# Projection phase of a two-layer hybrid decoder step: depthwise convolution by four column groups through DRAM, head-norm weights on VectorE, and a re-ordered opening

## The chip, the cores and the metric

One Trainium2 chip, one program on all 8 cores. Each core takes one prompt sequence of 2048 rows and 16 of the 128 sample sequences; the cores exchange nothing. The metric is the device time of the slowest core, in microseconds, as a median of several runs.

## The reference

Two layers over prompt rows (2048 x 1024 per core) and sample rows (16 x 1024 per core):

```
h = RMSNorm(x) ; projections = h @ w_in        # 1024 -> 3096 columns
glu = a_val * sigmoid(a_gate)                  # 256 channels
A: causal depthwise conv of glu, 31 taps -> + b_dw -> LayerNorm over channels -> silu -> @ w_pw + b_pw
B: trailing means over 2/4/8/16 rows minus the row -> per-group linear -> scale
C: 8 query heads, 2 kv heads of 64: RMSNorm per head (g_q, g_k), rotary on 16 of 64 dims,
   compressed + selected + window attention, mixed by sigmoid gates
x = x + [A*silu(z_a), B*silu(z_b), C*silu(z_c)] @ w_out
```

Outputs are also the key/value rows, the last GLU and pooling rows, and for the sample rows the caches moved on by one row (`win_s[:, 0:255] = cache_win[:, 1:256]` is a plain copy of 4 MB per layer and core).

## The kernel before

Every engine runs its own hand-written instruction list; waits are on semaphores, and a marked point such as `(l, 'ev', b, 'av', c)` is the count that a step raises. A layer is an entry (`*_enter`), barrier, phase A (projections, `*_phase_a`), phase B and C (compression and attention of the prompt), barrier, three sample phases, barrier. The change lies in the entry and in phase A.

**Opening.** For layer 0 GpSimd first issues the eight `w_in` loads (rows `kc`, all 3096 columns, cast to bf16 on the way), SyncE then issues sample rows, small tables, x tiles 0 and 1, the norm weight `WNB`, x tiles 2 and 3 and constants. `pool_tables` (three memsets of `KA`, `VX`, `VCX`, then eight table loads) runs on GpSimd ahead of barrier 1.

**Phase A** works on 16 tiles of 128 rows, four tiles (`BT`) to a block `b` of 512 columns. Per tile `t` TensorE does: q, k, v projections of the tile (24 matmuls, L773), eight transposes of h for tile t+4 (L664), eight transposes of q and k of tile t-1 (L675), then the groups of this tile's slot. `A_SLOTS` gives them by `t % 4`; each takes one of three PSUM banks in turn (`A_RING`, `A_BANK`), and a group waits until the group three before it was evicted (`A_BEFORE`). A projection group (`ag`, `av`, `bi`, `zc`, `za`, `zb`) is 8 matmuls of 512 columns (L692). `cv` is the convolution of one half (128 channels): 31 matmuls of 512 columns, each with a 128x128 diagonal matrix of one tap, `DG[:, c, j, :]`, and the GLU rows shifted by j (L704). `mean` and `sq` are sums over channels, `rs` spreads 1/std, `pw`, `pl` are the small products. In tile 0 the eight groups `s0` project the sample rows (L697). The diagonals are built in tile 0, 32 by ScalarE (L906) and 30 by VectorE (L1180).

Per tile the other engines form a ring: ScalarE squares q and k (L820, L822), VectorE sums per head (L1160), GpSimd takes the power -1/2 (L928), VectorE scales q and k out of PSUM (L1057, L1059), GpSimd multiplies by the norm weights `GAIN` (L933), VectorE turns the 16 rotary dims (`dve_rope`, L522 to L526) and casts to `QKB` (L1074, L1076), TensorE transposes in the next tile, VectorE copies out (L1087 to L1090). VectorE also makes h of tile t+4 (L1045) from x (two buffers, filled by SyncE) and a per-row scale that comes from ScalarE (L798) and GpSimd (L918). The block's mean is copied to SBUF by ScalarE (L874) and subtracted by GpSimd (L942); the pooling sums are GpSimd's, with a scaled copy `XW` of the input made there (L964).

Of the kernel before, what the change touches and what calls it, by code (L numbers as in the profile page):

```python
# [259 lines left out]
def pool_tables(e, P):  # L260

    q = P.pool_setup
    D = P.D
# [44 lines left out]

def sp_enter_first(e, P, l):
# [16 lines left out]
def sp_enter_rest(e, P, l):
    D = P.D
    v = P.vec_load
    e.dma_start(out=P.WNB, in_=D['w_norm'][l].partition_broadcast(128)).then_inc(v.s, v.dma(('wn', l)))
# [38 lines left out]

def pool_enter(e, P, l):
# [7 lines left out]
    for t in range(4):  # L377
        pool_a_root(e, P, l, t)
# [91 lines left out]
def sp_s0_states(e, P, l):  # L470
# [94 lines left out]
def a_items(t):  # L565
# [2378 lines left out]
```

## Time and profile before

| | us |
|---|---|
| median of 3 runs (lowest, highest) | 1790.21 (1788.26, 1797.12) |
| the profiled execution, its own time | 1786.32 |
| its slowest core (2), span | 1784.8 |
| spans of the 8 cores | 1751.9 to 1784.8 |
| granted TensorE clock, mean over the span | 0.897 |
| busy on that core: PE, ACT, DVE, POOL | 1346.0, 854.0, 803.4, 519.0 |

The profile is of one execution on core 2. Busy time of TensorE (PE) is the union of its matmuls, so a mean duration of one matmul (pipelined) is longer than its share. Phase A of layer 0 runs from 77 us to about 386 us, that of layer 1 from 965 us to about 1265 us. The granted clock is given as a share of the full 2.4 GHz; 0.5 is its lower level of 1.2 GHz.

### The profile page before, as it was taken

The numbers are of one execution on the slowest core, as the hardware profiler recorded it, in microseconds if no ns is written. First come the engines' busy times: TensorE is split into PE (matmuls) and PEld (weight loads), VectorE is DVE, ScalarE is ACT, GpSimd is POOL, SyncE is SP. The second block draws the span as 40 slices with busy tenths as digits, with TensorE's granted clock in tenths as the row PEclk, the third lists the DMA queues.
The fourth block names the chain that finished last, engine by engine and source line by source line (L and its number), as shares of the span: only waits on it lengthen the run. The fifth ranks groups of instructions, "written<-read, shape, count | busy, mean of one in ns | idle before, by whom it ended". The sixth has DMA issues, their size and how long they took to land.

```text
span 1784.8 us, 36623 instructions; the slowest of 8 cores (1751.9 to 1784.8 us)
## 1 busy us (share of the span) xinstructions
PE 1346.0 (75%) x11582; PEld 759.3 (43%) x11728; DVE 803.4 (45%) x2093; ACT 854.0 (48%) x1564; POOL 519.0 (29%) x577
## 2 busy tenths in 40 slices
PE   0278979985597999777345699999776899987775
PEld 0134434442244555455242344444333455545564
DVE  1255635546564543243123545545474555423432
ACT  1153433223376999353223534432244689974442
POOL 1446757661200000111102467677430000001010
PEclk9989989996899999888667899999887999998977
DMA  9502551254944323485962026312666623227474
GB/s 161 120 27 72 98 134 42 63 119 106 182 112 114 99 75 84 92 149 94 176 113 76 27 77 140 104 46 66 145 112 162 143 89 96 67 66 139 93 132 84
DMA packets 122144, 182.76 MB, mean 102 GB/s; under 512 B 47456, under 2 KB 97562, under 8 KB 115530
## 3 DMA queue, kind: packets, MB, share of 16 engines
q0 software_dynamic: 24128, 75.58, 25.6%
q1 hardware_dynamic: 97834, 104.84, 20.9%
q8 instruction: 104, 1.70, 0.4%
q14 instruction: 78, 0.64, 0.1%
HBM read 216.50 MB, written 49.22 MB: 149 GB/s over the span
## 4 chain that ended last, share of the span: by engine, by line
PE 49%; DMA 14%; DVE 11%; POOL 8%; issue 8%; ACT 5%; SPq 2%; POOLq 1%; DVEq 0%; another core or an unknown queue 0%; ACTq 0%
PE ps L692 7%; PE ps L1707 6%; PE ps L1676 5%; PE ps L1662 5%; PE ps L773 4%; PE ps L2044 3%; PE ps L2025 3%; DMA stage<-xp 3%; DMA arena<-qT_d 3%; DMA arena<-cache_win 3%; PE ps L704 2%; PE ps L1664 2%; PE ps L1657 2%; POOL arena L928 2%; DMA arena<-w_norm 2%
## 5 line engine op out<-in xcount | busy, mean ns | idle before, releaser
L1754 ACT ACTIVATE arena<-ps 128x512 bf16<-128x512 f32 (+8 forms) x788 | 434.0, 597 | 140.9 <-PE ps L1644 56.8
L1707 PEld LDWEIGHTS ps<-VX,arena 128*128 128x128 bf16 x2896 | 165.8, 98 | 181.4 <-issue 128.6
L1707 PE MATMUL ps<-VX,arena 128*128 128x65 bf16 x2896 | 208.6, 195 | 14.3 <-ACT arena L1754 8.0
L692 PE MATMUL ps<-arena 128*128 128x512 bf16 x866 | 200.8, 387 | 2.8 <-issue 1.4
L1662 PE MATMUL ps<-arena,KA 128*128 128x512 bf16 x504 | 189.2, 380 | 1.2 <-ACT arena L1754 0.4
L773 PE MATMUL ps<-arena 128*128 128x512 bf16 (+2 forms) x762 | 153.5, 358 | 20.6 <-POOLq L239 18.0
L1676 PE MATMUL ps<-arena 128*128 128x512 bf16 x490 | 153.9, 387 | 5.5 <-DVE arena L1872 3.4
L692 PEld LDWEIGHTS ps<-arena 128*128 128x128 bf16 x896 | 88.2, 100 | 105.0 <-issue 7.6
L773 PEld LDWEIGHTS ps<-arena 128*128 128x128 bf16 x768 | 75.7, 99 | 94.1 <-issue 24.2
L704 PE MATMUL ps<-arena 128*128 128x512 bf16 x486 | 109.9, 381 | 1.9 <-issue 1.5
L1961 POOL DMA_INDIRECT KT<-cache_cmp,IDX x4 | 3.8, 959 | 369.5 <-PE ps L1707 353.7
L2025 PE MATMUL ps<-identb,arena 128*128 128x128 bf16 x896 | 75.8, 258 | 29.2 <-ACT arena L2122 15.8
L2122 ACT COPY arena<-ps 128x1024 bf16<-128x1024 bf16 x64 | 63.8, 1011 | 61.2 <-PE ps L2025 60.5
L928 POOL TENSOR_TENSOR arena<-arena,nhalf 128x14 f32<-128x14 f32 x32 | 83.5, 2611 | 5.1 <-POOL arena L926 0.5
L2025 PEld LDWEIGHTS ps<-identb,arena 128*128 128x128 bf16 x896 | 69.4, 119 | 35.8 <-issue 34.8
L664 PE MATMUL ps<-identb,arena 128*128 128x128 bf16 x256 | 24.3, 252 | 74.3 <-DVE arena L1045 52.8
L933 POOL TENSOR_TENSOR arena<-arena 128x896 f32<-128x896 f32 x32 | 67.4, 2106 | 44.6 <-DVE arena L1059 44.6
L1057 DVE TENSOR_TENSOR arena<-ps,arena 128x512 f32<-128x512 f32 x32 | 22.1, 692 | 128.5 <-POOL GT L930 115.2
L1657 PE MATMUL ps<-arena,KT 128*128 128x512 bf16 x154 | 65.4, 427 | 14.9 <-DVE arena L1480 7.8
L704 PEld LDWEIGHTS ps<-arena 128*128 128x128 bf16 x496 | 47.7, 98 | 59.1 <-issue 4.5
L798 ACT ACTIVATE arena<-stage 128x1024 bf16<-128x1024 f32 x32 | 33.8, 1055 | 80.7 <-DMA stage<-xp 67.2
L1045 DVE SCALAR_TENSOR_TENSOR arena<-stage,arena 128x1024 bf16<-128x1024 f32 x32 | 44.0, 1379 | 55.3 <-POOL arena L918 54.8
(360 smaller groups left out, 2343.8 us busy)
## 6 DMA issues: line engine op xcount, KB each, us to landing
arena<-w_in POOLq DMA_DIRECT2D x16, 774.0 KB, 34.2
stage<-xp SPq DMA_DIRECT2D x16, 512.0 KB, 5.4
arena<-qT_d SPq DMA_DIRECT2D x128, 64.0 KB, 3.4
arena<-xp SPq DMA_DIRECT2D x16, 512.0 KB, 4.8
x<-arena SPq DMA_DIRECT2D x16, 512.0 KB, 2.7
stage<-x SPq DMA_DIRECT2D x16, 512.0 KB, 4.3
arena<-x SPq DMA_DIRECT2D x16, 512.0 KB, 4.8
y_p<-arena SPq DMA_DIRECT2D x16, 512.0 KB, 2.7
```

The lines of the kernel that those rows point to most:

```text
L692: i = e.matmul(ps[:, 0:BW], P.WINB[:, kc, c0:c0 + 128], HT[:, kc, :], start=kc == 0, stop=kc == 7)
L704: i = e.matmul(ps[:, 0:BW], P.DG[:, c, j, :], P.GLUB[:, c, 2 + j:2 + j + BW], start=j == 0, stop=j == 30)
L773: i = e.matmul(a_result(PS[1 + j], name), HT[:, kc, cols], a_columns(P, kc, name), start=kc == 0, stop=kc == 7)
L928: e.tensor_tensor(HR, P.HV, P.nhalf[:, 0:1].to_broadcast([128, 14]), ALU.pow).then_inc(q.s, q.up((l, 'hr', t)))
L933: e.tensor_tensor(X14, X14, P.GAIN, ALU.mult).then_inc(q.s, q.up((l, 'gain', t)))
L1657: i = e.matmul(b[:], P.KT2[:, 1, keys], P.QZ[qt % 3][g].rearrange("p a b -> p (a b)"), start=True, stop=mask is None)
L1662: i = e.matmul(b[:], P.KA[:, g, keys], P.QA[qt % 3][g].rearrange("p a b -> p (a b)"), start=True, stop=mask is None)
L1676: i = e.matmul(P.PS[6 + nb][:], P.MIXt[qt % 2][:, mc, :], P.WOUTB[:, mc, nb * 512:(nb + 1) * 512], start=mc == 0, stop=mc == 7)
L1707: i = e.matmul(bank[:, h4 * 65:(h4 + 1) * 65], pt[:, h4 * 128:(h4 + 1) * 128], P.VX[:, kt, 1 if kind == 'w' else 0, g, :], start=first and ...
L1754: e.activation(P.PT[C_PT[u]][0:rows, :], P.PS[C_BANK[u]][0:rows, :], AF.Exp, scale=0.125).then_inc(a.s, a.up((l, 'exp') + u))
L2025: i = e.transpose(ps[:, rr * 128:(rr + 1) * 128], P.AC[k][:, c0:c0 + 128], P.identb[:])
L2122: e.copy(P.XT4[:, j // 2, 0:8, s, :], bfv(P.PS[q_bank(n, j)])[:, 0:1024].rearrange("p (r c) -> p r c", r=8)).then_inc(a.s, a.up((l, 'xt', ...
```

## The change

- **Convolution.** `DG` and the shifted reads go. VectorE writes GLU rows (without history) to `GLUB`; SyncE stores them to a DRAM scratch `glu_d` and loads them back four times per channel half, each copy shifted by one row, into `GLU4`: partition `32*k + i` of group `q` holds channel `32*q + i` shifted by k. One matmul then does 4 taps of 32 channels: K = 4 x 32 partitions, 32 output columns. Per half 8 tap groups x 4 channel groups = 32 matmuls of 512 columns, output partitions `32*q`. The weights `TAP4` are made by one VectorE product in tile 0.
- **Head norms.** GpSimd's multiplication by `GAIN` goes; VectorE does it in pieces, the query's result going straight into `QKB`; ScalarE casts keys and values to `QKB` in the next tile (`act_a_cast`).
- **Mean.** `mean` and `sq` come last in the slot; VectorE subtracts the mean from PSUM (two scalar_tensor_tensor), ScalarE's copy and GpSimd's subtraction go. `XW` is made by ScalarE.
- **Order on VectorE.** Only the `cv` copies stay between norm and rope; `av` and the others are evicted after the key copies.
- **Sample rows** are projected in tile 1, their VectorE work is at the head of tile 2. The 4 MB cache copy is issued as 16 pieces, one per tile, where it was one DMA in tile 5.
- **Opening.** SyncE issues sample rows, `WNB`, x 0 and x 1 before the tables; GpSimd does the memsets first, waits for x 1, then issues `w_in` in parts: query/key/value columns, after two row scales the GLU columns and pooling and z_c columns, after the entry the gates; it joins barrier 1 without a drain and issues the tables past it.

```diff
-    [(0, 'cv', 1), (0, 'zb', 0), (0, 'zb', 1), (0, 'mean', 0), (0, 'sq', 0), (0, 'zc', 2), (0, 'zc', 3)],
+    [(0, 'cv', 1), (0, 'zb', 0), (0, 'zb', 1), (0, 'zc', 2), (0, 'zc', 3), (0, 'mean', 0), (0, 'sq', 0)],
...
-    rows = [(0, 's0', j) for j in range(len(S0_COLS))] if t == 0 else []
+    rows = [(0, 's0', j) for j in range(len(S0_COLS))] if t == 1 else []
...
+def sp_a_taps(e, P, l, b):
+    X = P.D['glu_d']
+    t0 = b * BW
+    for c in range(2):
+        o = P.out_glu[c]
+        e.wait_ge(P.dve_a.s, P.dve_a.at((l, 'ev', b, 'av', c)))
+        e.dma_start(out=X[c, :, t0:t0 + BW], in_=P.GLUB[:, c, :]).then_inc(o.s, o.dma((l, b)))
+    for c in range(2):
+        g = P.tap_move[c]
+        e.wait_ge(P.out_glu[c].s, P.out_glu[c].at((l, b)))
...
+        for k in range(4):
+            u0 = 30 - k if b == 0 else 0
+            u1 = min(RW, BW + 30 - k)
+            e.dma_start(out=P.GLU4[32 * k:32 * k + 32, 4 * c:4 * c + 4, u0:u1],
+                        in_=X[c, :, t0 - 30 + k + u0:t0 - 30 + k + u1].rearrange("(q i) u -> i q u", q=4)).then_inc(g.s, g.dma((l, b)))
...
-        for j in range(31):
-            i = e.matmul(ps[:, 0:BW], P.DG[:, c, j, :], P.GLUB[:, c, 2 + j:2 + j + BW], start=j == 0, stop=j == 30)
+        e.wait_ge(P.tap_move[c].s, P.tap_move[c].at((l, b)))
+        for m in range(8):
+            for q in range(4):
+                i = e.matmul(ps[32 * q:32 * q + 32, 0:BW], P.TAP4[:, 4 * c + q, m, :], P.GLU4[:, 4 * c + q, 4 * m:4 * m + BW],
+                             start=m == 0, stop=m == 7)
...
-    e.wait_ge(P.dve_a.s, P.dve_a.at((l, 'kn', t)))
-    e.tensor_tensor(X14, X14, P.GAIN, ALU.mult).then_inc(q.s, q.up((l, 'gain', t)))
...
+    e.tensor_tensor(X14[:, :, 0:16], X14[:, :, 0:16], P.GAIN[:, :, 0:16], ALU.mult).then_inc(d.s, d.up((l, 'turned', t)))
+    e.tensor_tensor(X14[:, 8:14, 16:64], X14[:, 8:14, 16:64], P.GAIN[:, 8:14, 16:64], ALU.mult).then_inc(d.s, d.up())
...
+    for g in range(2):
+        e.tensor_tensor(Q8[:, :, g, 16:64], X8[:, :, g, 16:64], G8[:, :, g, 16:64], ALU.mult).then_inc(d.s, d.up())
+    e.wait_ge(d.s, d.at((l, 'parts', t)))
+    for g in range(2):
+        e.tensor_tensor(Q8[:, :, g, 0:16], RA8[:, :, g, :], RB8[:, :, g, :], ALU.add).then_inc(d.s, d.up())
+    e.tensor_tensor(X14[:, 8:14, 0:16], P.RA[:, 8:14, :], P.RB[:, 8:14, :], ALU.add).then_inc(d.s, d.up((l, 'rope', t)))
...
+    elif name == 'mean':
+        e.wait_ge(d.s, d.at((l, 'cvb', b, 1)))
+        for cc in range(2):
+            e.scalar_tensor_tensor(P.CV[:, cc, :], ps[:, 0:BW], -1.0 / 256, P.CV[:, cc, :],
+                                   ALU.mult, ALU.add).then_inc(d.s, d.up((l, 'centred', b, cc)))
...
+def pool_open(e, P):
+    e.wait_ge(P.pool_s0.s, P.pool_s0.k)
+    e.memset(P.open[:], 0.0).then_inc(P.bar.s, 1)
+    for kc in range(8):
+        pool_w_gates(e, P, kc)
+    e.wait_ge(P.bar.s, 5)
+    pool_tables(e, P)
...
-                for kc in range(8):
-                    pool_w_in(e, P, 0, kc)
-                pool_setup(e, P)
+                pool_setup(e, P)
+                pool_table_grounds(e, P)
+                e.wait_ge(P.a_x[1].s, P.a_x[1].at((0, 1)))
+                for kc in range(8):
+                    pool_w_queries(e, P, kc)
```

## Rows read from the trace of the kernel before

**Rows 1.** The page's slices: busy tenths of TensorE in 40 slices of 44.6 us.
```profile
PE   0278979985597999777345699999776899987775
```
**Rows 2.** Stretches: length, busy time (instructions) by engine, granted clock, DMA share, GB/s.
```profile
50.00:60.00 10.00, 2.02 (x16) 1.55 (x16) 4.72 (x4) 2.60 (x4) 4.59 (x6) 1.00 0.53 122
...
0.00:77.40 77.40, 4.99 (x43) 3.93 (x43) 11.82 (x18) 11.22 (x16) 22.67 (x39) 1.00 0.77 138
77.40:178.00 100.60, 81.48 (x438) 40.90 (x447) 49.96 (x105) 42.42 (x97) 50.67 (x54) 0.92 0.22 61
178.00:254.50 76.50, 65.33 (x364) 32.42 (x368) 35.23 (x74) 27.30 (x53) 50.11 (x52) 0.93 0.61 130
254.50:321.10 66.60, 62.91 (x360) 31.57 (x363) 36.24 (x73) 26.42 (x50) 44.95 (x42) 1.00 0.15 48
321.10:385.60 64.50, 59.94 (x440) 31.01 (x444) 35.05 (x80) 17.81 (x37) 47.68 (x47) 0.99 0.28 65
965.30:1065.90 100.60, 79.80 (x439) 40.26 (x446) 49.36 (x105) 43.75 (x98) 51.63 (x52) 0.90 0.21 59
1065.90:1135.50 69.60, 64.23 (x362) 32.58 (x366) 37.16 (x74) 27.32 (x52) 50.17 (x51) 0.98 0.58 141
1135.50:1202.60 67.10, 62.99 (x361) 31.64 (x365) 34.89 (x73) 26.59 (x50) 45.20 (x42) 1.00 0.17 49
```
**Rows 3.** Timeline of the opening: start, duration, engine, line, operation [idle before, releaser].
```profile
19.55 1.06 ACT L798 ACTIVATE arena<-stage 128x1024 bf16<-128x1024 f32 x1 [13.87 <-DMA stage<-xp]
...
58.41 3.54 POOL L265 MEMSET KA<- 128x4096 bf16 x1
...
68.82 1.11 POOL L276 DMA_DIRECT2D VCX<-c_ov_p  x2
...
77.39 3.14 PE L773 MATMUL ps<-arena 128*128 128x512 bf16 x7 [18.04 <-POOLq L239]
```
**Rows 4.** DMA issues of the whole span: KB each, median us to landing.
```profile
arena<-w_in POOLq DMA_DIRECT2D x16, 774.0 KB, 34.2
stage<-xp SPq DMA_DIRECT2D x16, 512.0 KB, 5.4
...
qT_d<-arena SPq DMA_DIRECT2D x32, 128.0 KB, 1.9
```
**Rows 5.** Timeline of a steady block, 254 to 322 us.
```profile
254.84 6.85 PE L692 MATMUL ps<-arena 128*128 128x512 bf16 x31
...
257.52 0.69 DVE L1057 TENSOR_TENSOR arena<-ps,arena 128x512 f32<-128x512 f32 x1 [3.31 <-POOL GT L930]
...
258.83 2.08 POOL L933 TENSOR_TENSOR arena<-arena 128x896 f32<-128x896 f32 x1 [1.35 <-DVE arena L1059]
...
262.48 0.39 DVE L522 TENSOR_TENSOR arena<-arena,CS 128x224 f32<-128x224 f32 x1
...
263.83 0.43 DVE L1074 CAST arena<-arena 128x512 bf16<-128x512 f32 x1
...
284.98 6.87 PE L704 MATMUL ps<-arena 128*128 128x512 bf16 x31 [0.18 <-issue]
```
**Rows 6.** Timeline, TensorE: matmuls of smaller tiles, in the sample phases.
```profile
776.57 7.10 PE L2044 MATMUL ps<-arena,stage 64*64 64x508 bf16 x128 [1.05 <-DVE arena L2155]
...
854.45 0.42 PE L2324 MATMUL ps<-arena 128*32 128x129 bf16 x8
```
**Rows 7.** Timeline, TensorE: sample rows and the next projection, tile 0 to 1.
```profile
93.35 10.73 PE L697 MATMUL ps<-arena 128*16 128x512 bf16 x64
...
104.25 4.51 PE L773 MATMUL ps<-arena 128*128 128x512 bf16 x23 [0.16 <-issue]
```
**Rows 8.** Waits of TensorE, 970 to 1066 us: total, times, longest.
```profile
PE ps L664 <- DVE arena L1045: 10.0, 1, 10.0
PE ps L664 <- ACT arena L906: 7.8, 1, 7.8
```
**Rows 9.** Waits of ScalarE, 200 to 256 us: total, times, longest.
```profile
ACT arena L798 <- DMA stage<-xp: 14.5, 1, 14.5
```

More of the change, by code:

```diff
@@ L316, in sp_enter_first @@
         e.dma_start(out=P.XS[0:N], in_=D['xs']).then_inc(g.s, g.dma(l))
+        v = P.vec_load
+        e.dma_start(out=P.WNB, in_=D['w_norm'][l].partition_broadcast(128)).then_inc(v.s, v.dma(('wn', l)))
+        for t in range(2):
+            sp_a_load(e, P, l, t)
         g = P.tab_load
@@ L376, in pool_enter @@
     e.tensor_tensor(r[0:N, 2:3], r[0:N, 1:2], P.nhalf[0:N, 0:1], ALU.pow).then_inc(q.s, q.up(('rms', l)))
-    for t in range(4):
+    for t in range(2):
+        pool_a_root(e, P, l, t)
+    if l == 0:
+        for kc in range(8):
+            pool_w_glu(e, P, kc)
+        for kc in range(8):
+            pool_w_pool(e, P, kc)
+    for t in range(2, 4):
         pool_a_root(e, P, l, t)
@@ L669, in pe_a_qk_transposes @@
     p = P.pe_a
-    e.wait_ge(P.dve_a.s, P.dve_a.at((l, 'cast', t)))
+    e.wait_ge(P.dve_a.s, P.dve_a.at((l, 'rope', t)))
+    e.wait_ge(P.act_a.s, P.act_a.at((l, 'cast', t)))
     if t > 0:
@@ L830, in act_a_tile, with act_a_cast @@
     e.copy(P.VX[:, t, :, :, 0:64], v[:, 1:3, 0:128].rearrange("p b (g d) -> p b g d", g=2)).then_inc(a.s, a.up((l, 'vx', t)))
+def act_a_cast(e, P, l, t):
+    a = P.act_a
+    e.wait_ge(P.dve_a.s, P.dve_a.at((l, 'rope', t)))
+    if t > 0:
+        e.wait_ge(P.pe_a.s, P.pe_a.at((l, 'qkt', t - 1)))
+    e.wait_ge(a.s, a.at((l, 'v', t)))
+    e.copy(P.QKB[:, 512:1024], P.PJ[t % 2][:, 512:1024]).then_inc(a.s, a.up((l, 'cast', t)))
 def act_a_group(e, P, l, it):
@@ L1184, in dve_phase_a @@
             dve_a_keys(e, P, l, t - 1)
+        for it in a_items(t):
+            if it[1] != 'cv' and it not in early:
+                dve_a_group(e, P, l, it)
         if t == 1:
-            dve_s0(e, P, l)
-        if tt == 3:
-            dve_a_group(e, P, l, (b, 'sq', 0))
+            dve_s0_sums(e, P, l)
     dve_a_keys(e, P, l, NT - 1)
@@ L2611, in place_signals @@
     P.c_load = [P.sig('c_load%d' % i) for i in range(2)]
+    P.out_glu = [P.sig('out_glu%d' % i) for i in range(2)]
+    P.tap_move = [P.sig('tap_move%d' % i) for i in range(2)]
     P.out_x = [P.sig('out_x%d' % i) for i in range(2)]
@@ L2684, in place_buffers @@
     A.off = zone2
-    P.MEAN = take([BW], F32); P.XW = P.MEAN
-    P.TOUT = [P.MEAN[:, i * 256:(i + 1) * 256] for i in range(2)]
+    P.XW = take([2, BW], F32)
+    P.TOUT = [P.XW[:, i, 0:256] for i in range(2)]
     P.HT = [HT0, take([8, BW], BF16)]
@@ L2703, in place_buffers @@
     P.SB = take([16 + BW], F32); P.DB = take([2, BW], BF16)
-    P.GLUB = take([2, 32 + BW], BF16)
-    P.DG = take([2, 31, 128], BF16)
+    glub_at = A.off
+    P.GLUB = take([2, BW], BF16)
+    P.GLU4 = take([8, RW], BF16)
+    P.TAP4 = take([8, 8, 32], BF16)
     top = A.off
@@ L2872, in _ @@
                     if l == 0:
[L2873 to L2874 removed]
+                        pool_open(e, P)
+                    else:
+                        barrier(e, P, 3 * l + 1)
                     pool_phase_a(e, P, l)
```

195 lines of the change are left out of this document (115 added, 80 removed).

## The prediction, written before the result

> **What bounds the kernel now.** I read the slices first: TensorE is nearly idle in the first two, and then at seven to nine tenths over phase A [rows 1]. The stretches say how full. In the third block of either layer TensorE is busy 62.9 of 66.6 us and 63.0 of 67.1 us, at full clock, with VectorE at 36, GpSimd at 45, ScalarE at 27 and the DMA engines at 15 to 17% [rows 2]. So a steady block is bound by TensorE and nothing else is near. Three other blocks are longer than this floor: the first of each layer (100.6 us from its first matmul), and the second of layer 0 (76.5 us, DMA share 0.61) [rows 2]. What ends the waits there is a third reading. TensorE waits 7.8 us for ScalarE's diagonals and 10.0 us behind the sample rows' VectorE work [rows 8]; in block 1 of layer 0 ScalarE stands 14.5 us before an x tile that lands late [rows 9], which is where the one 4 MB cache copy runs. The opening is 77.4 us with 5 us of TensorE work [rows 2], ended by GpSimd's barrier, 18 us after TensorE was ready [rows 3].
>
> **Convolution.** Before, one half is 31 matmuls in 6.87 us, 0.22 us each [rows 5]; a block has two, 13.7 us of its 62.9. After, it is 32 matmuls of the same 512 columns, so everything hangs on whether the four column groups run at once. Side by side they make 8 rounds; one after the other they make 32 steps and gain nothing. Two rows bear on it. 128 matmuls of 64x64 with 508 columns take 7.10 us [rows 6], 0.222 us for four: tiles that share rows but not columns, with different moving data, do run together. Nearer still, eight matmuls of exactly the new form, 128 rows by 32 columns at all four column positions, take 0.42 us for 129 columns [rows 6]; one after the other at 0.22 us per 512 columns they would need 8 x 0.055 = 0.44 us plus the pipeline, and this was in a stretch at the lower clock (0.5), where it would be double. So 8 x 0.222 = 1.8 us per half. Bounds: 1.8 and 7.1 us. Gain per block 13.7 - 3.6 = 10.1 us, 8 blocks, 81 us if nothing else becomes the bound.
>
> A change of tile shape shows no cost in the rows: full-width groups end, 16-column sample matmuls follow, and behind those the next projection starts after 0.16 us of idle [rows 7]. With two switches per half, 32 in all, that is at most 5 us. The Trainium skill (TensorEngine Tiling (Array Packing), section Key Properties) says that a change of tiling mode drains TensorE; by that rule it would be a full pipeline each time, and this trace shows no more than those 0.16 us.
>
> **Its transfers.** Per block SyncE now waits for both `av` evictions, issues two stores, waits for them (a 128 KB store lands in 1.9 us [rows 4]) and issues eight loads, some 0.5 us of issue each, near 138 KB each. I put the data at 2 x 0.5 + 1.9 + 8 x 0.5 + 3 = 10 us after `av`. The convolution comes two slots later, behind a whole tile and the q, k, v part of the next: 13 + 6 us. Hidden, with 9 us to spare. What is queued behind the SyncE wait is the x load of tile t+7, delayed some 7 us; it lands in 5.4 us [rows 4] and is wanted a tile later, so it is just hidden. Without that cover a late x costs what [rows 9] shows.
>
> **Does the block really shrink to TensorE's new sum?** TensorE: 62.9 - 10.1 = 52.8 us. The ring of VectorE per tile is h 1.28, head sums 1.1, then 3.31 idle for GpSimd's power [rows 5], norms 1.24, rope, copies 1.2. The old rope and casts are 0.39 + 2 x 0.27 + 0.39 + 2 x 0.42 = 2.2 us. The new list has eleven products: by element count from the 224-element row at 0.39 and the cast of 512 at 0.43 [rows 5] I get 0.39 + 0.46 + 0.93 for the turned part, 0.7 for the query rest, 0.65 for the sums: 3.1 us. So a tile costs VectorE 0.9 us more, and GpSimd's 2.08 us with its 1.35 us of waiting leaves the path [rows 5]. Bounds: 0 (the old casts were sometimes stretched by GpSimd's use of memory) to 2 us. With `av` evicted last, the longest VectorE round is the first tile of a block: 1.28 + 1.08 + 3.3 + 1.24 + 3.1 + 0.87 + 1.2 + 1.4 = 13.5 us, against 4.7 + 1.2 + 6.85 = 12.75 us of TensorE; the others come to 11.3, 10.7 and 12.6 us, in sum 48. Followed through four tiles, TensorE ends at 12.8, 26.6, 39.7 and 55.2 us. I take 56 us per steady block, with 53 (TensorE alone) and 62 (every tile one VectorE hand-off late, 1.5 us) as bounds. Mean and `XW`: GpSimd loses 2 x 1.3 and 2 x 1.9 us a block, VectorE gains 1.4, ScalarE 1.2 + 2 for the casts; all under 45 us busy of 56, costed at nothing beyond this.
>
> **First blocks.** The diagonals (9 us of ScalarE, 6 of VectorE) become one VectorE product of 2048 elements, some 2.2 us, under TensorE's groups: the wait of 7.8 us goes. Sample rows move one tile on, the same 10.7 us [rows 7]. Their chain (ScalarE 1, sums 1.1, power 3, VectorE 5 to 7) now stands ahead of h of tile 6: TensorE idles about 7 us in tile 2 and 3 in tile 3, where it was 10.0. Tiles: 12.8, 23.5, 18, 18.3: 72.6 us between the marks where it was 94.2 in layer 1 (first ScalarE gate of tile 0 to that of tile 4). Gain 21.6 us.
>
> **Opening.** Before, x 0 is seen at 19.6 us [rows 3] though such a load takes 5.4 us [rows 4]: it shares the engines with w_in. The DMA engines are full up to 50 us and half busy from 50 to 60 [rows 2], so the last part landed near 54 us. GpSimd's memsets (two of 3.5 us), table issues (to 70 us) and drain then hold the barrier until 77.4 us [rows 3]. After: x 1 lands near 11 us, the q/k/v part is 1304 of 3096 columns, 42% of a transfer that took 50 us, so 21 us and more beside x 2 and 3: about 35 us. x 2 and 3 are asked for near 20 us and land at 31 to 37. GpSimd meanwhile has 24 issues of 0.56 us (13 us), then the last row scales: entry done at 44 us. Then 16 gate issues and the tables (14 us) stand before its phase A, and ScalarE waits for x 4: tile 0's transposes come at about 58 us, its groups end at 65 us, where it was 93.35 [rows 7]. The GLU columns are there by 40 us; gates by 65 to 68, needed at 78. Gain 28 us; bounds 15 (GpSimd's issues block) and 35 (nothing blocks).
>
> **Sum.** Layer 0: opening and block 0, from 178 to 65 + 23.5 + 18 + 18.3 + 5.4 = 130.5: 47.5. Block 1: 76.5 - 56 = 20.5, of which 10 is the cache copy now in 16 pieces of 255 KB. Block 2: 10.6. Block 3 (64.5 us [rows 2]): 10. Layer 1: 21.6 + 13.6 + 11.1 + 10. In all 145 us. From the profiled 1786.3 that is 1641 us; the median of the runs stood 4 us above that execution, so 1645 us.
>
> **Rivals.** *The ring of hand-offs sets the tile* (chance 0.2): VectorE is at 40 of 56 us with a 3.3 us hole per tile; at 61 to 62 us per block 6 blocks give back 35 us: 1680. For it: the first tile's round is already above TensorE's. Against: the slack of the others. *Fewer than four column groups at once* (0.07): if the fourth goes alone, a half takes 3.6 us, 16 x 1.8 = 28 us given back, 1673; all one after the other, 1726. Against both: [rows 6]. The Trainium skill (TensorE: Matmul & The Clock Gate, section Step-by-step: what each phase is for) calls the streaming interface of the fourth column group not supported because of a bug; this is the rule that would make that 1673, and the eight matmuls of [rows 6] speak against it. *The opening gives nothing* (0.06): GpSimd blocks in its 40 issues; w_in parts of 512 B a row move slowly; 28 us back, 1673. *Slower* (0.03): SyncE's single queue. If the tap loads, behind a store and its landing, come so late that TensorE waits in each block, the price is that wait x 8; it decides at 145 / 8 = 18 us of stall per block, which needs the taps 37 us after `av` where I have 10. *Main case* (0.64): 1645, own range 1620 to 1672.
>
> Within 0.5% (9 us), about what a measurement of this kernel can tell from no change, I leave 0.02: it needs a serial convolution and a lost opening together. Slower 0.03, faster 0.95. The range of 1610 to 1700 takes in the ring, three column groups and the lost opening; it leaves out 1726 and the slower case.
>
> **What the profile would show.** The `cv` group of 32 matmuls in 1.8 us (7 if serial); no wait of TensorE on the tap loads; the steady block at 55 to 57 us with VectorE's busy time near 40; if the ring binds, waits of the h transposes on L1045's successor. First matmul of phase A at 42 to 48 us, transposes of tile 4 near 58. The ScalarE wait on x in block 1 of layer 0 under 3 us. Wrong it would be made by a clock at 0.5 for longer in the denser phase, or by attention phases, untouched here, growing.

## The result, and the profile after

The changed kernel takes 1713.57 us (median of 4 runs, 1711.96 to 1747.4), beside 1789.24 us for the kernel before on the same chip: a ratio of 0.957, 95% interval 0.952 to 0.962. It is faster, as forecast, but by 73 us between the profiled executions (1786.3 and 1713.3) where the sum said 145, and 1713 lies outside the range of 1610 to 1700. In some executions below the granted clock of some cores stood near 0.8 for long stretches; the ratios leave out the executions that this lengthened most, and block times are read where the clock was not held down so.

The page of the profile after, core 7 (span 1711.8 us): busy time of the engines.

```profile
PE 1297.1 (76%) x11744; PEld 726.2 (42%) x11744; DVE 837.9 (49%) x2171; ACT 856.7 (50%) x1540; POOL 416.4 (24%) x556
```

TensorE is busy 49 us less than before. Stretches of the changed kernel, columns as in [rows 2]: blocks 1 and 2 of layer 0; block 2 of layer 1; and 5 us inside block 2 of layer 0.

```profile
137.50:201.40 63.90, 56.02 (x366) 28.30 (x364) 43.54 (x91) 30.00 (x57) 33.60 (x43) 0.92 0.57 122
201.40:266.60 65.20, 56.04 (x370) 28.33 (x367) 41.90 (x90) 28.88 (x55) 29.12 (x34) 0.95 0.38 94
...
1061.70:1126.90 65.20, 56.03 (x369) 28.38 (x367) 41.90 (x90) 28.90 (x56) 29.40 (x34) 0.95 0.33 91
249.00:254.00 5.00, 5.00 (x45) 2.16 (x44) 1.18 (x3) 1.22 (x2) 3.00 (x3) 0.54 0.55 160
```

The 66.6 us of block 2 in [rows 2] have become 65.2: TensorE's busy time fell by 6.9 us and 5.5 of them came back as idle time. TensorE's waits in that block (total, times, longest):

```profile
PE ps L747 <- DVE arena L1131: 6.6, 1, 6.6
PE ps L865 <- DVE arena L1144: 1.6, 1, 1.6
PE ps L820 <- DVE arena L1240: 0.8, 1, 0.8
```

All 9.0 us of it lie in or behind one tile, the third. This is that tile and the start of the next, all engines in order of time (start, duration, engine, line, operation, idle before and releaser). L816 and L820 are `pw` and `pl`, L795 the convolution, L747 the transposes of h, L1131 h, L1144 the norm, L1201 the convolution's cast, L1164 to L1177 VectorE's products with the norm weights and the rotary dims; on GpSimd L1051 to L1058 are the pooling sums, L1068 the differences, L1028 the power.

```profile
228.70 2.62 POOL L1068 TENSOR_TENSOR arena<-arena 64x512 bf16<-64x512 f32 x2 [7.25 <-PE ps L820]
...
229.81 1.91 PE L795 MATMUL ps<-arena 128*32 128x512 bf16 x32
...
233.16 2.62 POOL L1028 TENSOR_TENSOR arena<-arena,nhalf 128x14 f32<-128x14 f32 x1
...
236.09 0.69 DVE L1144 TENSOR_TENSOR arena<-ps,arena 128x512 f32<-128x512 f32 x1 [5.21 <-ACT arena L956]
...
237.08 1.06 POOL L1051 TENSOR_TENSOR arena<-arena 128x527 f32<-128x527 f32 x1
...
237.16 1.26 DVE L1201 CAST arena<-arena 128x512 bf16<-128x512 f32 x1
...
238.28 1.06 POOL L1053 TENSOR_TENSOR arena<-arena 128x525 f32<-128x525 f32 x1
...
238.35 1.25 DVE L1164 TENSOR_TENSOR arena<-arena 128x224 f32<-128x224 f32 x1
...
239.49 1.05 POOL L1056 TENSOR_TENSOR arena<-arena 128x521 f32<-128x521 f32 x1
...
239.52 1.34 DVE L1165 TENSOR_TENSOR arena<-arena 128x288 f32<-128x288 f32 x1
...
240.69 1.30 POOL L1058 TENSOR_TENSOR arena<-arena 128x513 f32<-128x513 f32 x1
...
240.78 1.45 DVE L1167 TENSOR_TENSOR arena<-arena,CS 128x224 f32<-128x224 f32 x1
...
242.15 0.26 DVE L1168 TENSOR_TENSOR arena<-arena,CS 128x112 f32<-128x112 f32 x1
...
242.19 2.87 POOL L1068 TENSOR_TENSOR arena<-arena 64x512 bf16<-64x512 f32 x2 [0.20 <-POOL arena L1058]
...
242.34 1.33 DVE L1169 TENSOR_TENSOR arena<-arena,CS 128x112 f32<-128x112 f32 x1
...
246.74 1.28 DVE L1131 SCALAR_TENSOR_TENSOR arena<-stage,arena 128x1024 bf16<-128x1024 f32 x1
...
248.28 1.01 PE L747 MATMUL ps<-identb,arena 128*128 128x128 bf16 x8 [6.63 <-DVE arena L1131]
...
250.07 3.60 PE L795 MATMUL ps<-arena 128*32 128x512 bf16 x32
...
254.99 0.38 DVE L1164 TENSOR_TENSOR arena<-arena 128x224 f32<-128x224 f32 x1
...
255.29 0.45 DVE L1165 TENSOR_TENSOR arena<-arena 128x288 f32<-128x288 f32 x1
```

Two things are to be seen. First, GpSimd stands 7.25 us until TensorE has run `pl` of the block before and so freed the buffer of the differences; these then go ahead of the tile's power, so the norm starts at 236.09, 10.36 us after the head sums, where the next tile needs 4.5. This is not new: in the third tile of block 2 of the kernel before, the norm starts 10.25 us after the head sums, under a TensorE tile that was 5 us longer (the old convolution half).

```profile
280.55 1.09 DVE L1160 TENSOR_REDUCE arena<-arena 128x14 f32<-128x896 f32 x1
...
290.80 0.69 DVE L1057 TENSOR_TENSOR arena<-ps,arena 128x512 f32<-128x512 f32 x1 [4.75 <-POOL GT L930]
```

Second, from 237 to 245 us each VectorE operation that meets a GpSimd sum ends 0.2 to 0.4 us after that sum: one product for one sum, 1.25 to 1.45 us each, where L1164 and L1165 take 0.38 and 0.45 us a tile later with GpSimd's sums over. L1168, which starts in the gap behind the last sum, takes its 0.26. The norm, one of whose inputs is in PSUM, keeps its 0.69 us, but meets only a short power of GpSimd's (0.55 us). h comes late, TensorE stands 6.63 us, and the granted clock in the 5 us behind that is 0.54, so that the next convolution half takes 3.60 us and not 1.91.

The opening and the first block, beside [rows 3], [rows 7] and [rows 8]: the first projection; h of tile 4; and TensorE's idle time in tiles 2 and 3.

```profile
44.82 6.67 PE L865 MATMUL ps<-arena 128*128 128x512 bf16 x24 [6.20 <-SPq L242]
59.21 1.01 PE L747 MATMUL ps<-identb,arena 128*128 128x128 bf16 x8 [7.72 <-DVE arena L1131]
...
103.00 1.01 PE L747 MATMUL ps<-identb,arena 128*128 128x128 bf16 x8 [7.00 <-DVE arena L1131]
...
119.78 0.61 PE L747 MATMUL ps<-identb,arena 128*128 128x128 bf16 x8 [3.97 <-DVE arena L1131]
```

### The profile page after: what moved, and what is told of

Its sections match the earlier page's. It is cut to its first block, busy times and chain, and to the rows that moved or that the text cites. A ratio compares the mean times of both kernels' runs of the same rounds, so it can differ in the third digit from the quotient of the medians.

```text
span 1711.8 us, 37086 instructions; the slowest of 8 cores (1689.1 to 1711.8 us)
## 1 busy us (share of the span) xinstructions
PE 1297.1 (76%) x11744; PEld 726.2 (42%) x11744; DVE 837.9 (49%) x2171; ACT 856.7 (50%) x1540; POOL 416.4 (24%) x556
## 4 chain that ended last, share of the span: by engine, by line
PE 59%; DMA 11%; DVE 11%; issue 8%; ACT 4%; POOL 4%; SPq 3%; DVEq 0%; another core or an unknown queue 0%; ACTq 0%; POOLq 0%
PE ps L783 10%; PE ps L1812 6%; PE ps L1767 6%; PE ps L1781 6%; PE ps L865 6%; DMA arena<-cache_slc,arena 4%; PE ps L2149 4%; PE ps L2130 3%; DMA arena<-qT_d 3%; PE ps L1762 2%; PE ps L1769 2%; PE ps L795 2%; SPq L1668 2%; PE ps L788 1%; DMA y_p<-arena 1%
## 5 line engine op out<-in xcount | busy, mean ns | idle before, releaser
L1767 PE MATMUL ps<-arena,KA 128*128 128x512 bf16 x544 | 203.9, 379 | 0.1
L783 PE MATMUL ps<-arena 128*128 128x512 bf16 x896 | 202.1, 384 | 0.0
L1781 PE MATMUL ps<-arena 128*128 128x512 bf16 x512 | 160.2, 386 | 3.8 <-DVE arena L1977 2.4
L783 PEld LDWEIGHTS ps<-arena 128*128 128x128 bf16 x896 | 86.8, 99 | 109.6 <-issue 13.4
L865 PEld LDWEIGHTS ps<-arena 128*128 128x128 bf16 x768 | 75.0, 99 | 87.2 <-issue 20.4
L2130 PE MATMUL ps<-identb,arena 128*128 128x128 bf16 x896 | 71.9, 248 | 29.8 <-ACT arena L2227 17.2
L747 PE MATMUL ps<-identb,arena 128*128 128x128 bf16 x256 | 25.5, 260 | 83.2 <-DVE arena L1131 79.4
L1762 PE MATMUL ps<-arena,KT 128*128 128x512 bf16 x180 | 76.4, 426 | 13.8 <-DVE arena L1585 7.8
L1028 POOL TENSOR_TENSOR arena<-arena,nhalf 128x14 f32<-128x14 f32 x32 | 83.2, 2601 | 4.8
L2130 PEld LDWEIGHTS ps<-identb,arena 128*128 128x128 bf16 x896 | 64.8, 113 | 37.2 <-issue 35.6
L1144 DVE TENSOR_TENSOR arena<-ps,arena 128x512 f32<-128x512 f32 x32 | 22.1, 692 | 98.2 <-POOL GT L1030 68.2
L1748 PE MATMUL ps<-arena,KC 128*7 128x512 bf16 (+15 forms) x64 | 28.2, 440 | 54.7 <-DMA arena<-qT_d 54.0
L2260 DVE COPY arena<-ps 128x1024 bf16<-128x1024 bf16 x64 | 43.8, 688 | 49.6 <-PE ps L2130 49.4
L2149 PE MATMUL ps<-arena,stage 64*64 64x508 bf16 x1024 | 61.0, 395 | 8.0 <-DVE arena L2260 6.7
L1131 DVE SCALAR_TENSOR_TENSOR arena<-stage,arena 128x1024 bf16<-128x1024 f32 x32 | 41.2, 1287 | 52.3 <-POOL arena L1018 51.9
L747 PEld LDWEIGHTS ps<-identb,arena 128*128 128x128 bf16 x256 | 20.4, 116 | 91.6 <-issue 88.9
```

Source lines behind the costliest of these rows:

```text
L747: i = e.transpose(bfv(P.PS[0])[:, kc * 128:(kc + 1) * 128], P.hb[t % 2][:, kc * 128:(kc + 1) * 128], P.identb[:])
L783: i = e.matmul(ps[:, 0:BW], P.WINB[:, kc, c0:c0 + 128], HT[:, kc, :], start=kc == 0, stop=kc == 7)
L865: i = e.matmul(a_result(PS[1 + j], name), HT[:, kc, cols], a_columns(P, kc, name), start=kc == 0, stop=kc == 7)
L1028: e.tensor_tensor(HR, P.HV, P.nhalf[:, 0:1].to_broadcast([128, 14]), ALU.pow).then_inc(q.s, q.up((l, 'hr', t)))
L1762: i = e.matmul(b[:], P.KT2[:, 1, keys], P.QZ[qt % 3][g].rearrange("p a b -> p (a b)"), start=True, stop=mask is None)
L1767: i = e.matmul(b[:], P.KA[:, g, keys], P.QA[qt % 3][g].rearrange("p a b -> p (a b)"), start=True, stop=mask is None)
```

## Experiments

Each edit is to the changed kernel, unless said. The changed kernel run again, beside the runs with the norm weights back on GpSimd, the convolution alone and the four parts, took 1710.33 us, a ratio of 0.959 (0.951 to 0.968).

### GpSimd's pooling sums and differences cut to 16 to 32 columns

```diff
-    e.tensor_tensor(SA[:, 1:16 + BW], X[:, 1:16 + BW], X[:, 0:15 + BW], ALU.add).then_inc(q.s, q.up())
+    e.tensor_tensor(SA[:, 1:33], X[:, 1:33], X[:, 0:32], ALU.add).then_inc(q.s, q.up())
```

> The changed kernel with GpSimd's pooling sums cut from 512 columns to 16 (the pooling mixer's values are left out, all waits and instructions stay). Theory A: the steady block stands at 65 us because GpSimd's long sums run beside VectorE's new products in the third tile (1.25 to 1.45 us each where the same product takes 0.39 alone) and hold back the power behind them; then the third block of layer 0 falls from 65.2 to 56 to 58 us, the products all read below 0.6 us, and the time falls to 1660 to 1675 us. Theory B: the ring of hand-offs and the larger number of VectorE products set the tile, whatever GpSimd does; then the block stays above 63 us and the time above 1700 us.

Block 2 of layer 0 on core 0 and its third tile (lines are one further on here):

```profile
188.60:243.80 55.20, 52.87 (x362) 27.27 (x366) 34.53 (x90) 28.77 (x55) 19.68 (x34) 1.00 0.41 108
```

```profile
221.42 0.69 DVE L1145 TENSOR_TENSOR arena<-ps,arena 128x512 f32<-128x512 f32 x1 [3.41 <-ACT arena L956]
...
223.18 0.51 DVE L1166 TENSOR_TENSOR arena<-arena 128x288 f32<-128x288 f32 x1
...
226.45 1.28 DVE L1132 SCALAR_TENSOR_TENSOR arena<-stage,arena 128x1024 bf16<-128x1024 f32 x1
```

The block is 55.2 us, 10.0 less, and TensorE's busy time in it 52.87: the forecast of 56 and 52.8. Blocks 1 and 2 at a granted clock of 1.00 were 53.7 to 55.3 on every core. From the norm to h it is 5.03 us here and 10.65 above: 5.6 us were VectorE held up beside sums and differences. The order on GpSimd is unchanged: it still stands for `pl`, and the norm still starts 8.56 us after the head sums, without a wait of TensorE for h. The profiled execution took 1679.28 us, where 1660 to 1675 was expected; its cores 4 and 5 ran blocks 1 and 2 at a granted clock of 0.81, and the spans of the other six are 1619.2 to 1655.3 us.

### The sums one tile later

Half 0 in the third tile of the block and half 1 in the fourth, in place of the second and third:

```diff
-            pool_a_sums(e, P, l, b, 0)
...
         elif tt == 2:
+            pool_a_sums(e, P, l, b, 0)
+        elif tt == 3:
             pool_a_sums(e, P, l, b, 1)
```

> The changed kernel with the pooling sums of half 0 moved from the block's second tile to its third and those of half 1 (with the tail copy) from the third to the fourth; nothing is left out. Theory A: the power of the third tile no longer waits behind the difference that waits for TensorE's pl product, and the stretched products move to the fourth tile, which has 15 us of TensorE work; block 59 to 61 us, time 1680 to 1692 us. Theory B: no change, 1705 to 1720 us.

```profile
191.00:249.40 58.40, 53.65 (x372) 28.00 (x379) 44.09 (x96) 28.94 (x55) 31.42 (x37) 1.00 0.44 110
```

```profile
243.16 1.33 DVE L1170 TENSOR_TENSOR arena<-arena,CS 128x112 f32<-128x112 f32 x1
```

Blocks 1 and 2 take 58.4 to 61.4 us where the granted clock was 0.94 or more, and two executions took 1696.17 and 1699.99 us, above the 1680 to 1692 expected (in the first, four cores ran block 1 at 0.81). `pl` no longer holds GpSimd ahead of a power: the norm of the third tile starts 5.25 us after the head sums. The products are stretched as before (VectorE 44.09 us busy), in tiles where less hangs on them; one wait for h of 3.0 us stays. So neither of the two things costs the block its 10 us alone: with the power late and the products short it was 55.2 us, with the products stretched and the power in time 58.4. The wait of 6.6 us needs both in one tile. The edit moves the power and the products at once, so it does not price them one by one.

### h ahead of the norm on VectorE

```diff
-        dve_a_h(e, P, l, t + 4)
+        if t == 0:
+            dve_a_h(e, P, l, 4)
...
+        dve_a_h(e, P, l, t + 5)
```

> The changed kernel with VectorE making h of tile t+5 between the norms and the rotary products of tile t, instead of h of tile t+4 at the head of tile t+4-4; nothing is left out. TensorE's idle time sits in front of the h transposes (13.3 us in two blocks, 6.6 us at once). If what is late on VectorE bites only through h, that wait goes and the block falls to 58 to 60 us and the time to 1675 to 1690 us; it would also show that the stretching itself costs little. If the chain bites through the power and the norms just as much (theory A, second half), the block falls only to 62 to 63 us and the time to 1695 to 1702 us.

```profile
1083.80:1148.00 64.20, 55.77 (x368) 28.05 (x366) 41.64 (x90) 28.70 (x55) 30.21 (x34) 0.95 0.32 89
```

```profile
PE ps L759 <- DVE KA L1191: 5.9, 1, 5.9
```

1732.53 us, ratio 0.963 (0.949 to 0.977), and third blocks of 63.2 to 64.8 us where the clock was 0.95 or more: nothing gained, and neither of the two expectations met (58 to 60, or 62 to 63 us). The wait of 6.6 us for h is gone and one of 5.9 us stands in its place, for the bank of the query and key transposes. This fits a round of VectorE that is too long wherever h stands in it.

### One column group after the other

```diff
-        for m in range(8):
-            for q in range(4):
+        for q in range(4):
+            for m in range(8):
```

> The changed kernel with the 32 matmuls of a convolution half in the order of column groups (eight taps of one group, then the next), so that neighbours share their column group; same work, same result. If the four groups run at once only when they alternate, a half takes 7 us at full clock where it took 1.9, and TensorE becomes the bound again: block 66 to 69 us where it was 65, time 1735 to 1775 us, less than the 82 us of added TensorE work because 9 us of it per block fall into present idle time. If the order does not matter, 1.9 us and 1713 us.

```profile
203.50:271.60 68.10, 61.40 (x369) 30.99 (x367) 41.91 (x90) 28.87 (x55) 29.16 (x34) 0.95 0.35 86
```

```profile
231.93 4.53 PE L795 MATMUL ps<-arena 128*32 128x512 bf16 x32 [0.18 <-issue]
```

1751.85 us, ratio 0.971 (0.955 to 0.986); four cores of the profiled execution (0, 1, 6 and 7) ran blocks near a clock of 0.8, so the price of the order is better read from the block, 68.1 us for 65.2. The same 32 matmuls take 4.53 us at full clock where they took 1.91 with neighbours in different groups. So the four groups do run at once, the fourth with them, and fully only if the program alternates them. The 7 us expected for a half did not come: in this order it is 0.14 us each, where a full-width matmul of 512 columns takes 0.22, and what makes them shorter is not shown.

### The norm weights on GpSimd again

```diff
-    e.tensor_tensor(X14[:, :, 0:16], X14[:, :, 0:16], P.GAIN[:, :, 0:16], ALU.mult).then_inc(d.s, d.up((l, 'turned', t)))
...
+    e.tensor_tensor(X14, X14, P.GAIN, ALU.mult).then_inc(q.s, q.up((l, 'gain', t)))
```

> The changed kernel with the head-norm weights multiplied by GpSimd again, in one product of 896 columns ahead of its sums (VectorE keeps the rotary products, two sums and plain copies into the query buffer). Theory A (VectorE's products run into GpSimd's long sums): VectorE has two products fewer, and what it still does comes right behind GpSimd's product, before the sums start; but 3.4 us of waiting come back per tile. Block 61 to 64 us, time equal to or 5 to 30 us below the changed kernel: the part does not pay in this order. Theory B (number of hand-offs): the extra hand-off to GpSimd makes every tile longer; block 67 us and more, time above the changed kernel by 15 us.

```profile
197.20:261.80 64.60, 56.20 (x378) 28.26 (x379) 33.90 (x83) 29.39 (x55) 39.32 (x39) 0.97 0.38 96
```

1718.31 us, ratio 0.966 (0.958 to 0.974), 8 us above the changed kernel beside it and not to be told from it by the intervals. VectorE is 8 us less busy per block and blocks 1 and 2 are no shorter (63.9 to 67.5 us for 62.5 to 65.2), while block 1 starts at 132.1 to 135.8 us for 136.1 to 139.8: in the steady blocks, moving the weights bought nothing while the products they became run beside the sums.

### The kernel before with the new convolution alone

The convolution's part of the change, made to the kernel before:

```diff
-        for j in range(31):
-            i = e.matmul(ps[:, 0:BW], P.DG[:, c, j, :], P.GLUB[:, c, 2 + j:2 + j + BW], start=j == 0, stop=j == 30)
...
+        for m in range(8):
+            for q in range(4):
+                i = e.matmul(ps[32 * q:32 * q + 32, 0:BW], P.TAP4[:, 4 * c + q, m, :], P.GLU4[:, 4 * c + q, 4 * m:4 * m + BW],
```

> The kernel before with only the convolution changed: GLU rows through DRAM, 32 matmuls in four column groups, weights by one product. Everything else as before. By the prediction's arithmetic TensorE loses 10 us per block; by theory A the ring of before (GpSimd's product, XW and mean included: 45 us of GpSimd per block) lets through only a part: block 62 to 65 us where it was 66.7, first blocks 12 us shorter each from the diagonals, time 45 to 65 us below the kernel before. If the ring has no room at all, 66 us per block and 25 us below.

```profile
242.90:311.10 68.20, 56.98 (x369) 28.54 (x367) 34.51 (x72) 26.65 (x51) 45.09 (x42) 0.95 0.26 67
```

```profile
DVE arena L1081 <- POOL GT L953: 18.3, 4, 9.1
DVE arena L524 <- POOL arena L956: 6.4, 3, 2.3
```

Two executions took 1792.62 and 1783.76 us, those of the kernel before on that chip 1774.98 to 1790.13: no gain, although the convolution is 9.4 us a block shorter (1.91 and 2.46 us in this block). The first blocks are 8 to 9 us shorter (86 us for 94 and 95 on the mean of the cores), but block 2 is 68.2 us, where it was 66.6 [rows 2], and in layer 1 block 1 takes 70.6 to 74.7 us (65.8 to 69.7 before) and block 3 65.5 to 68.2 (62.5 to 63.5). VectorE stands for GpSimd's power and its weights for 24.7 us of block 2. It was much the same before, 17.8 and 4.4 us, but under a busy TensorE; now TensorE idles 11.2 us (3.7 before), and its busy time falls by 5.9 us only, at a granted clock of 0.95 for 1.00. So TensorE's saving had to be matched on the ring. Why block 2 became longer than before, and not only as long, is open.

### GpSimd's pooling work in four parts, each behind the tile's last product

```diff
+        if t > 0:
+            e.wait_ge(P.dve_a.s, P.dve_a.at((l, 'rope', t)))
+        if tt == 0 and b > 0:
+            pool_a_differences(e, P, l, b - 1, 1)
+            pool_a_tail(e, P, l, b - 1)
...
+            pool_a_adds(e, P, l, b, 0)
...
+            pool_a_differences(e, P, l, b, 0)
+        elif tt == 3:
+            pool_a_adds(e, P, l, b, 1)
```

> The changed kernel with GpSimd's pooling work in four parts, one per tile (sums of half 0, differences of half 0, sums of half 1, differences of half 1 with the tail), each waiting for the last rotary sum of its tile, so that it runs beside VectorE's copies, h and head sums and not beside the products. Same result. Theory A: no product above 0.6 us, block 55.5 to 57.5 us against 53.7 to 55.3 with the sums cut short and 58.4 to 60 with the sums one tile later; time 65 to 75 us below the changed kernel. If waiting for the products only moves the delay into the next power, block 60 us or more.

Blocks 1 and 2 of layer 0 on core 5, and in the third tile the same product, then GpSimd's differences:

```profile
135.40:189.20 53.80, 52.98 (x365) 27.21 (x363) 37.22 (x91) 29.79 (x57) 34.48 (x42) 1.00 0.70 152
...
189.20:247.20 58.00, 55.08 (x370) 28.60 (x368) 36.52 (x90) 29.11 (x56) 31.79 (x37) 0.97 0.44 105
```

```profile
225.00 0.45 DVE L1181 TENSOR_TENSOR arena<-arena 128x288 f32<-128x288 f32 x1
...
227.37 3.47 POOL L1076 TENSOR_TENSOR arena<-arena 64x512 bf16<-64x512 f32 x2 [4.59 <-DVE arena L1193]
```

1661.94 us, ratio 0.933 (0.923 to 0.943): 48 us below the changed kernel beside it, where 65 to 75 were expected. The products take 0.27 to 0.45 us, and VectorE is 5 to 6 us less busy per block at the same list of work. The norm of the third tile starts 5.25 us after the head sums: the edit takes away the late power as well as the stretching. Run again on another occasion:

> The same kernel as the one with GpSimd's pooling work in four parts, run again beside the others, to see whether its gain over the changed kernel (1661.9 against 1710.3, measured on one chip) holds on another occasion. If it is the stretching of VectorE's products that was removed: ratio to the kernel before 0.925-0.94, steady blocks of 54-58 us. If the first measurement was a lucky chip: ratio above 0.945.

Two executions took 1669.42 and 1664.8 us beside 1791.26 of the kernel before, blocks again 53.9 to 58.0 us.

### The same, with h of tile 6 ahead of the sample rows

```diff
-        if t == 2:
-            dve_s0(e, P, l)
-        dve_a_h(e, P, l, t + 4)
+        if t != 2:
+            dve_a_h(e, P, l, t + 4)
...
+        if t == 2:
+            dve_s0(e, P, l)
...
+        if t == 1:
+            dve_a_h(e, P, l, 6)
```

> GpSimd's pooling work in four parts, as in the fastest kernel so far, and on VectorE the h of tile 6 is made ahead of the sample rows' evictions and head sums (it has all it needs there), with the rest of the sample rows' VectorE work behind tile 2's head sums, in the hole in which VectorE waits for GpSimd's power. In the kernel with four parts TensorE idles 8.4 us in tile 2 of block 0 of layer 1, ended by h, and 0.3 us in tile 3. If the sample rows' chain on VectorE (about 10 us from head sums to h) is what holds the first block, the 8.4 us go in both layers, of which 1-3 us may come back as a later norm of tile 2: block 0 of layer 1 from 73.3 to 65-68 us and the run 12-16 us below the kernel with four parts, a ratio to the kernel before of 0.918 to 0.93. Rival: the chain only moves, since the norm of tile 2 now waits behind 7 us of sample work, so the convolution's copies and the q/k transposes of tile 3 come late: the idle shows in tile 3 instead and block 0 stays at 72-74 us, the ratio at 0.933.

TensorE in block 0 of layer 1, without and with the edit:

```profile
923.97 1.01 PE L747 MATMUL ps<-identb,arena 128*128 128x128 bf16 x8 [8.37 <-DVE arena L1147]
```

```profile
933.63 4.73 PE L865 MATMUL ps<-arena 128*128 128x512 bf16 x24 [3.24 <-DVE arena L1160]
942.67 1.01 PE L747 MATMUL ps<-identb,arena 128*128 128x128 bf16 x8 [4.31 <-DVE arena L1147]
```

1659.49 us, ratio 0.931 (0.924 to 0.939): the same as without it. The 8.4 us in tile 2 are gone and 7.6 us stand in tile 3, as the rival said; the block is 70.3 to 74.6 us over the eight cores where it was 72.7 to 74.5.

### The cache copy in one piece again

```diff
+        if t == 5:
+            o = P.out_st
+            e.dma_start(out=P.D['win_s'][l, :, 0:255, :], in_=P.D['cache_win'][l, :, 1:256, :]).then_inc(o.s, o.dma())
```

> The changed kernel, but the 4 MB copy of the sample cache is again one DMA, issued in tile 5 of each layer, where the change issues 16 pieces. If the copy in one piece was what held block 1 back, beside the late x tile (in the kernel before, block 1 of layer 0 took 76.5 us against 66.6 of the next, that of layer 1 69.7 against 67.1), block 1 goes from 64 to 72-74 us in layer 0 and by 2-3 us in layer 1: about 11-12 us slower, near 1722. The rival: with TensorE done sooner per tile a late x costs more, since the block has less cover: 15-20 us slower. The other rival: the tap loads of the convolution now share the DMA engines with the copy and TensorE also waits for them: a wait on the GLU4 loads of some us appears in block 1. If the pieces do nothing: 1710 within 5 us.

Ratio 0.961 (0.953 to 0.970), not to be told from the changed kernel's; the interval does not exclude the 11 to 12 us expected either. Four cores ran block 1 of layer 0 at a granted clock of 0.88 to 0.95 and block 2 at 0.95. This is their block 1 on cores 5 and 4, the shortest and the longest, and the waits on core 4 for x (ScalarE) and behind it (TensorE):

```profile
134.90:199.30 64.40, 55.94 (x367) 28.17 (x365) 43.42 (x91) 29.70 (x58) 33.80 (x43) 0.95 0.79 169
...
139.50:211.40 71.90, 57.60 (x362) 28.73 (x365) 43.43 (x91) 29.69 (x58) 33.85 (x43) 0.91 0.71 151
```

```profile
ACT arena L890 <- DMA stage<-xp: 10.4, 1, 10.4
...
PE ps L783 <- ACT arena L976: 5.9, 1, 5.9
```

On cores 2, 3, 4 and 5 block 1 takes 71.3, 68.0, 71.9 and 64.4 us with the copy in one piece, and 63.9, 63.8, 63.6 and 63.6 with the pieces. ScalarE stands 9.0, 6.9, 10.4 and 5.0 us for the x tile, and TensorE 4.4, 2.6, 5.9 and 0.6 us for the ScalarE work behind that; on the same cores of the changed kernel neither wait is there. So the one piece holds back the x tile that [rows 9] shows late, and the pieces are worth 1 to 8 us of block 1 in layer 0. In layer 1 all cores ran at a clock near 0.8, which leaves that block open.

### The first barrier joined behind the gates and tables

```diff
-    e.memset(P.open[:], 0.0).then_inc(P.bar.s, 1)
     for kc in range(8):
         pool_w_gates(e, P, kc)
-    e.wait_ge(P.bar.s, 5)
     pool_tables(e, P)
+    e.memset(P.open[:], 0.0).then_inc(P.bar.s, 1)
+    e.wait_ge(P.bar.s, 5)
```

> The changed kernel, but GpSimd joins the first barrier only after its sixteen gate-column loads and eight table loads have been issued, as in the kernel before; the parted weight loads and the early row scales stay. In the changed kernel the first matmul of phase A is at 44.8 us. If the join ahead of these issues is what brings the opening's gain, the first matmul moves by 24 issues of about 0.56 us plus, 13-14 us, to 58-59 us; tile 0's own transposes of h of tile 4 waited until 59.2 us for GpSimd's row scale in the changed kernel, so of the 14 us only part reaches the end of block 0: I expect the mark of tile 4 to move from 137.5 by 3-8 us and the run near 1717. Rival: everything behind moves by the full 14 us, 1725. Other rival: the tables were waited for anyway, nothing moves.

```profile
55.46 3.15 PE L865 MATMUL ps<-arena 128*128 128x512 bf16 x7 [16.44 <-POOL open L415]
```

Over the 8 cores the first projection moves from 43.5 to 47.2 us to 54.9 to 59.0, by 11 us on the mean, and the start of block 1 from 135.3 to 139.2 us to 145.8 to 149.4, by 10.5. The move was smaller than the 13 to 14 us expected, and nearly all of it stays: my 3 to 8 us were wrong, and the rival was right that nothing absorbs it. Two executions took 1723.3 and 1744.05 us (1717 expected, 1725 by the rival); in the slower one cores 4 and 5 ran blocks 2 and 3 at a clock of 0.78. The early join is worth some 10 us of the opening's gain.

## Why the prediction was wrong, point by point

The sum by its pieces, between ScalarE's gates of tiles 0, 4, 8 and 12 (core 2 before, core 7 after); block 3 ends where TensorE goes over to the compression:

| | forecast | measured |
|---|---|---|
| opening and block 0, layer 0 | 47.5 | 178.0 - 137.5 = 40.5 |
| block 1, 2, 3, layer 0 | 20.5, 10.6, 10 | 12.6, 1.4, 4.1 |
| block 0, layer 1 | 21.6 | 94.1 - 77.9 = 16.2 |
| block 1, 2, 3, layer 1 | 13.6, 11.1, 10 | 5.6, 1.9, 0.3 |
| everything else | 0 | -9.7 |
| sum | 145 | 73 |

The six blocks 1 to 3 miss 50 of the 72 us that are lacking.

**The step that failed** is "Does the block really shrink to TensorE's new sum?", and in it two terms of VectorE's round. TensorE's side was right: 52.8 forecast, 52.87 and 52.98 measured where nothing stalls it. The first term is the products. They are ten (the prediction counts eleven), and each taken alone they were right or better: 0.38 and 0.45 us in the rows above, 2.6 us for all ten with the sums cut short, 3.1 forecast. In the third tile they took 7.4. What I did not ask is what GpSimd does at that moment. Its sums, 1.06 us each, stand right behind the power that releases the norm, so they run beside exactly the work that the change moved to VectorE, and a product that meets a sum waits for it: 5.6 us with the cast in the third tile, outside the bound of 2 us that I had written down for it; the old casts, stretched at times, had shown the effect, and I took it for a detail. The second term is the wait for the power, put at 3.3 us in every tile. In the third it starts behind the differences and `pl`, and the norm begins 10.36 us after the head sums, not 4.5; the 10.25 us of the kernel before were there to be read. So the longest round is the third (23.4 us from one h to the next), where the prediction had the first (13.5 us) and 10.7 for the third. Against the run with the sums cut short the norm is 1.8 us later (8.56 there) and h another 5.6, and TensorE waits 6.63 us. The block's 65.2 us against 55.2: 6.8 more idle (9.2 against 2.3) and 3.2 more busy time, at a granted clock of 0.95 against 1.00, with 0.54 in the 5 us behind the stall.

The Trainium skill, in SBUF — State Buffer, section Who interferes with whom, says that a VectorE instruction with two inputs in SBUF contends with a GpSimd instruction that reads SBUF, that one blocks for the whole of the other's instruction, and that copies and casts in the two-port mode do so as well. The trace agrees: L1164 with both inputs in SBUF 1.25 us against 0.38, the cast L1201 1.26 against 0.43; VectorE's copies out of PSUM keep 0.35, 0.21 and 0.23 us beside a sum in the kernel with four parts. By that rule each of GpSimd's four sums and two differences (1.06 to 1.4 us) would hold up one VectorE instruction for most of its length, an estimate of 5 to 7 us from these rows; measured are 5.6.

**The ring as a rival** had the right engine and a wrong mechanism: a hand-off late in every tile, 61 to 62 us. TensorE's waits of the block all lie in or behind one tile. The late power of that tile is a hand-off of the ring, but alone it left the block at 55.2 us.

**Right.** The convolution: 1.91 us a half at full clock (1.8 forecast), no wait of TensorE on the tap loads on seven cores and one of 1.5 us on the eighth; fewer column groups at once, and SyncE's queue, did not happen. A fourth column group that does not run beside the others would have made a half 3.6 us; 1.91 decides against that here, and so against the rule that the prediction cites for it, that the streaming interface of this group is not supported (the Trainium skill, TensorE: Matmul & The Clock Gate, section Step-by-step: what each phase is for). The first projection at 44.8 us (42 to 48), tile 4's transposes at 59.2 (58), TensorE idle 7.0 and 4.0 us in tiles 2 and 3 of block 0 (7 and 3). In block 1 of layer 0 ScalarE does not wait for x on seven cores, and 0.9 us on the eighth (under 3 us).

**Off in size.** Opening and block 0 of layer 0: tile 0's groups ended at 68.3 us and not at 65, and the block lost 3 us more to the same cause (on the mean of the cores block 0 is 81.3 us and with the four parts 78.4; tile 4's mark is then at 131.1 to 136.8 us for the forecast 130.5, whose terms add up to 130.2). Block 0 of layer 1: 77.9 us for 72.6; with the four parts it is 72.7 to 75.3, so most of this is the same cause. The cache copy in pieces: 10 us credited, 1 to 8 found. Mean and `XW`, the casts: nothing on the path, as costed. "Everything else" is 9.7 us longer on the cores compared, mostly the stretch from layer 0's compression to layer 1; such stretches differ by 10 us and more from core to core in either kernel (636 to 651 us from tile 12's mark to layer 1 before, 639 to 653 after, 628 to 651 with four parts). The attention part alone is 5 us longer on the mean of the cores (580 before, 585 after, 578 and 582 with four parts); its cause is open.

Of the 72 us that were missing, four parts on GpSimd bring 48 back (blocks 1 and 2 of 53.8 to 58.0 us for the forecast 56). The rest is the opening, block 3 of either layer (57.6 us and more, where 54.5 and 52.5 were forecast) and that spread.

## What to carry to other kernels

Before work is moved from GpSimd to VectorE, look up which GpSimd instruction will run at the moment when it starts, and where in the block VectorE already waits longest: the price here was not the moved work's own duration but, per instruction, the rest of the GpSimd instruction beside it, and the cure can be a wait that holds GpSimd back until VectorE is through. A faster engine gains nothing by itself when the ring around it was nearly as long (the new convolution alone: 9.4 us a block saved, none kept). And a stall of TensorE is paid twice where the granted clock falls behind it (6.6 us idle, then 5 us at 0.54). Last, read every core before a null result is believed: one core of four showed a price of under 1 us for the copy in one piece, the others 4 to 8 us.

## What the runs showed of the hardware

- 32 matmuls of 128 rows by 32 columns by 512 take 1.91 us with the four column groups in turn and 4.53 us group by group.
- VectorE beside GpSimd: one product per GpSimd instruction, 1.25 to 1.45 us where it takes 0.27 to 0.45 alone. GpSimd is slowed too, a sum beside VectorE's h took 1.86 us where it takes 1.06 (kernel with four parts).
- After 6.63 us of idle TensorE, 5 us at a granted clock of 0.54.
- With the 4 MB copy issued as one DMA, ScalarE stood 5.0 to 10.4 us for an x tile; with 16 pieces, at most 0.9.
